# Squared-relu stages: the first hidden group goes by seven products instead of the plain product

## The chip, the cores and the metric

The kernel runs on one core of one Trainium2 chip. The metric is the device time of one execution in microseconds (us). Three runs of the kernel before gave 2464.03, 2461.25 and 2464.31 us, so the median is 2464.03. A run of the profiler is a fourth execution.

Engines are named as the profile names them: PE is the matrix engine (PEld its weight load), DVE the vector engine, ACT the scalar engine, POOL the GpSimd engine, SP the engine whose queue issues the DMAs.

## The reference, cut to what matters

The program is two blocks of two layers each: attention of four kinds and feed-forward stages, for 512 tokens of width 1024 in float32. The change is in the two squared-relu stages of the first block, `ffn0` and `ffn1`:

```
D_MODEL = 1024; SEQ = 512; D_FF = 4096
DEEPNORM_ALPHA = (2 * DEPTH) ** 0.25          # DEPTH = 2

def _sqrelu_mlp(x, w_up, w_down):
    return jnp.square(jax.nn.relu(x @ w_up)) @ w_down

for i in range(DEPTH):
    m = mla(x) if i == 0 else diff_attention(x)
    x = _layernorm(DEEPNORM_ALPHA * x + m, ln_mix_g[i], ln_mix_b[i])
    x = _layernorm(DEEPNORM_ALPHA * x + _sqrelu_mlp(x, ffn_w_up[i], ffn_w_down[i]), ln_ffn_g[i], ln_ffn_b[i])
```

The residual enters with the factor DEEPNORM_ALPHA = 1.414, called ALPHA in the kernel.

## The kernel before, in words

Every float32 operand of a product is split into a high part (rounded to `fp32r`) and a low part (the difference), and each product is three matmuls: high by high, high by low, low by high. For a weight matrix ACT makes the high part (`act_split`, `w_hi`, 128x2048) and POOL the low part (`split_low`, `w_lo`, four quarters of 128x512). Weights come in units of 1 MB. A unit lies in one of two slots of `w_raw`; its DMA may start when POOL is through with the unit two before it.

A squared-relu stage goes over 16 groups of 256 hidden columns. Group g has two units: `u<g>`, 256 columns of `w_up`, and `d<g>`, 256 rows of `w_down`. PE computes the two hidden blocks of `u<g>` (`up`, 48 matmuls of 128x512), ACT applies relu and square, and PE multiplies the result by `d<g>`. PE runs one group ahead: up 1, down 0, up 2, down 1, and so on.

Groups 1 to 13 (NR is 13) do the lower product by seven products instead of eight (`pe_relu_products`): the 512 tokens, the 256 hidden columns and the 1024 output columns are each cut in halves, which gives a 2x2 by 2x2 block product, and seven products of sums and differences of blocks (`RELU_ORDER`) replace the eight of the plain way. One product is 6 matmuls of 128x512, a group 42. What a group needs for that, in the order of its data:

- DVE makes sums and differences of the blocks of the weights, `weight_mixes`: three instructions, into `joined` and in place in `w_raw`. So it comes before the splits, and ACT's split of `d<g>` waits for it. ACT splits `joined` too (`joined_high`), and POOL makes its low part in three instructions (`joined_low`, `split_lo`).
- DVE makes sums and differences of the squared values, `mix`: three instructions; ACT makes their high part (`mixes_high`), DVE the low part (`mixes_low`). The unmixed blocks that two products take are `corners_high` and `corners_low`.
- Five of the seven products have PSUM banks that rotate (`RELU_BANKS`): DVE adds each to a sum in SBUF (`evict`), and a later product that takes the same bank waits for that. Two stay in their banks over all groups. At the end DVE adds the sums to the residual (`fold`).

Group 0 went by the plain product (`first_down`): 8 blocks of 6 matmuls, each added by DVE to the residual with the factor ALPHA (L2524). The last two groups are plain too (`pe_last_groups`).

The order of the work is written out by hand, engine by engine: `pe_relu_mlp`, `act_relu_mlp`, `dve_relu_mlp` and `relu_mlp` of `pool_program` and `sp_program` are the five programs of a stage, and each engine works through its own in order. Semaphores join them: `pe.wait_ge(*m.upto(name, n))` waits until event `name` has happened n times.

One piece of other work lies in `ffn0`: `dve_rope(m, dve, "diff", 2)` computes the rotary angles of the next attention stage, 8 instructions of 128x512 on DVE, each of which waits for the one before it (L2454 to L2460), followed by `act_rope` on ACT. `ffn1` has no such piece.

Of the kernel before, what the change touches and what calls it, by code (L numbers as in the profile page):

```python
# [27 lines left out]
NR = G1 - 3  # L28
PRODUCTS = 7
# [85 lines left out]
RELU_ACC = KC + len(FOLDS) + KC  # L115
# [122 lines left out]
def plan():  # L238
# [25 lines left out]
    def relu_mlp(t):  # L264
        for g in range(G1 + 1):
            if g < G1:
                unit(f"{t}.u{g}"), done(f"{t}.u{g}", 0, 1)
            if g:
                unit(f"{t}.d{g - 1}", 2 if 1 < g < NR + 2 else 1)
            if g == 1:  # L270
                done(f"{t}.d0", *range(KC))
            elif 1 < g < NR + 2:
                done(f"{t}.d{g - 1}", *range(PRODUCTS))
        last_two([f"{t}.d{G1 - 2}", f"{t}.d{G1 - 1}"])
# [231 lines left out]
def sp_program(m, sp):  # L506
# [89 lines left out]
    def relu_mlp(t, layer, beside):  # L596
# [3 lines left out]
        tall([f"{t}.d0"], down, [0])  # L600
# [135 lines left out]
def pool_program(m, pool):  # L736
# [52 lines left out]
    def relu_mlp(t):  # L789
        with pool.Fori(0, (NR - 1) // 2) as i:  # L790
            for e in range(2):
                gs = range(1 + e, NR, 2)
                n = INDEX[f"{t}.d{gs[0]}"]
                split_low(i * 4 + n, n % 2, 2048)
                joined_low(t, [g - 1 for g in gs], i)
# [3 lines left out]
        joined_low(t, [NR - 1])  # L799
# [132 lines left out]
def pe_last_groups(m, pe, t, groups, beside, beside_at):  # L932
# [633 lines left out]
def pe_relu_mlp(m, pe, t, beside, beside_at=7):  # L1566
# [73 lines left out]
def pe_relu_products(m, pe, t, gs, i=None):  # L1640
# [4 lines left out]
    def evicted(more):  # L1645
        pe.wait_ge(*m.upto(f"{t}_evicted", along(i, [ROTATING * (g - 1) + more for g in gs])))
# [552 lines left out]
def act_relu_mlp(m, act, t):  # L2199
# [711 lines left out]
def dve_relu_mlp(m, dve, t, norm, end):  # L2911
# [27 lines left out]
    def weight_mixes(gs, i=None):  # L2939
        names = [f"{t}.d{g}" for g in gs]  # L2940
        dve.wait_ge(*m.upto(f"w_landed{slot(names)}", along(i, [LANDED[INDEX[n]] for n in names])))
        if gs[0] > 1:
            dve.wait_ge(*m.upto(f"{t}_w_mix_lo", along(i, [3 * g - 3 for g in gs])))
        dve_weight_mixes(m, dve, t, names, along(i, [3 * g - 2 for g in gs]))

    def evict(gs, k, i=None):
# [5 lines left out]
        if gs[0] > 1:  # L2952
            dve.wait_ge(*m.upto(f"{t}_evicted", along(i, [ROTATING * (g - 2) + k + 1 for g in gs])))
        elif into:
            dve.wait_ge(*m.upto(f"{t}_acc", KC))
        if gs[0] == 1 and not into:
# [51 lines left out]
    end(by_tile(TAIL_ADDS, dve_last_groups(m, dve, t, G1, True)), folded_complete(KC))  # L3008
# [326 lines left out]
```

## Time and profile before

| | |
|---|---|
| three runs | 2464.03, 2461.25, 2464.31 us; median 2464.03 |
| profiled execution | 2461.31 us, its span 2459.5 us |
| PE | 2442.9 us busy, 99% of the span |
| DVE | 1472.4 us, 60% |
| POOL | 1315.2 us, 53% |
| ACT | 986.8 us, 40% |
| granted clock of PE | 0.999 of full speed over the span |

The span is from the first to the last instruction; 1.8 us of the execution lie around it. Matmuls are pipelined: the profile gives 389 ns for a matmul of 128x512, but the next starts before it ends, so what a matmul costs is read from start to start. In the timeline a row is one instruction or several alike in sequence ("x4"), with the start, the time and, in brackets, the idle time of the engine before it and what ended it.

### The profile page before, as it was taken

How to read it: one execution, taken by the hardware profiler on the slowest of the kernel's cores; microseconds unless marked ns; L12 is line 12 of the kernel's file. 1: busy time of each engine (PE TensorE's matmuls, PEld its weight loads, DVE VectorE, ACT ScalarE, POOL GpSimd, SP SyncE). 2: the span in 40 equal slices, each digit the busy share in tenths (PEclk: the TensorE clock that was granted, in tenths of full speed). 3: DMA queues.
4: the chain of work that ended last, by engine and by line, in shares of the span. 5: the costliest groups of instructions: out<-in, count | busy, mean ns of one | idle time of the engine just before them, and what ended most of it. 6: DMA issues, size and time to landing. Idle time of an engine off the chain costs nothing.

```text
span 2459.5 us, 32143 instructions
## 1 busy us (share of the span) xinstructions
PE 2442.9 (99%) x11945; PEld 2032.1 (83%) x11945; DVE 1472.4 (60%) x1973; ACT 986.8 (40%) x1352; POOL 1315.2 (53%) x957
## 2 busy tenths in 40 slices
PE   9999999999999999999999999999999999999998
PEld 8778888888888888888888888888888888888887
DVE  6657777786685677784334566666224133466667
ACT  4445444444565444444324333333332223433332
POOL 4224677754333677764423566665444443566664
PEclk9999999999999999999999999999999999999999
DMA  5212333332222233333221323333322322232222
GB/s 184 66 52 91 103 102 102 103 120 87 69 69 86 87 103 103 104 101 103 69 69 56 123 97 101 103 103 115 100 84 71 103 69 85 96 103 100 96 97 84
DMA packets 173705, 230.94 MB, mean 94 GB/s; under 512 B 11671, under 2 KB 128541, under 8 KB 173469
## 3 DMA queue, kind: packets, MB, share of 16 engines
q1 hardware_dynamic: 173596, 229.44, 28.4%
q8 instruction: 75, 1.23, 0.2%
q14 instruction: 34, 0.27, 0.0%
HBM read 227.32 MB, written 2.10 MB: 93 GB/s over the span
## 4 chain that ended last, share of the span: by engine, by line
PE 65%; issue 21%; POOL 12%; DVE 2%; DMA 0%; ACT 0%; POOLq 0%; SPq 0%; DVEq 0%; ACTq 0%
POOL w_lo L747 12%; PE banks L838 11%; PE banks L840 11%; PE banks L839 11%; PE banks L1636 6%; PE banks L1635 6%; PE banks L1634 6%; PE banks L849 1%; PE banks L851 1%; PE banks L850 1%; PE banks L1121 1%; PE banks L1142 1%; PE banks L1090 1%; PE banks L1077 1%; PE banks L1096 1%
## 5 line engine op out<-in xcount | busy, mean ns | idle before, releaser
L747 POOL TENSOR_TENSOR w_lo<-w_raw,w_hi 128x512 fp32r<-128x512 f32 (+1 forms) x820 | 1140.1, 1421 | 1125.0 <-ACT w_hi L1919 1115.1
L1919 ACT ACTIVATE w_hi<-w_raw 128x2048 fp32r<-128x2048 f32 x204 | 390.4, 1914 | 457.4 <-PE banks L1636 123.7
L838 PE MATMUL banks<-h_hi,w_hi 128*128 128x512 f32 x1448 | 567.5, 392 | 0.3 <-POOL w_lo L747 0.3
L840 PE MATMUL banks<-h_hi,w_lo 128*128 128x512 f32 x1448 | 563.6, 389 | 0.0
L839 PE MATMUL banks<-h_lo,w_hi 128*128 128x512 f32 x1448 | 563.5, 389 | 0.0
L838 PEld LDWEIGHTS banks<-h_hi,w_hi 128*128 128x128 f32 x1448 | 271.8, 188 | 62.5 <-issue 4.2
L839 PEld LDWEIGHTS banks<-h_lo,w_hi 128*128 128x128 f32 x1448 | 271.9, 188 | 56.9 <-issue 1.2
L840 PEld LDWEIGHTS banks<-h_hi,w_lo 128*128 128x128 f32 x1448 | 271.8, 188 | 56.8
L770 POOL TENSOR_TENSOR split_lo<-tokbuf,split_hi 128x512 fp32r<-128x512 f32 x132 | 176.5, 1366 | 0.0
L2526 DVE TENSOR_TENSOR x_residual<-x_residual,banks 128x512 f32<-128x512 f32 x103 | 69.9, 684 | 132.1 <-PE banks L851 85.7
L3019 DVE TENSOR_TENSOR work<-banks,work 128x512 f32<-128x512 f32 x44 | 30.4, 691 | 191.6 <-PE banks L840 191.6
L2959 DVE TENSOR_TENSOR x_residual<-x_residual,banks 128x1024 f32<-128x1024 f32 x52 | 63.3, 1217 | 134.0 <-PE banks L1636 134.0
L1634 PE MATMUL banks<-w_hi,act_hi 128*128 128x512 f32 x352 | 137.0, 389 | 0.0
L1636 PE MATMUL banks<-w_hi,act_lo 128*128 128x512 f32 x352 | 136.9, 389 | 0.0
L1635 PE MATMUL banks<-w_lo,act_hi 128*128 128x512 f32 x352 | 136.9, 389 | 0.0
L2223 ACT ACTIVATE act_hi<-work 128x1280 fp32r<-128x1280 f32 x26 | 33.2, 1277 | 208.7 <-DVE work L2933 208.7
L3061 DVE TENSOR_TENSOR work<-work,banks 128x1024 f32<-128x1024 f32 x80 | 97.7, 1221 | 18.8 <-PE banks L1636 9.9
L1634 PE MATMUL banks<-split_hi,act_hi 128*128 128x512 f32 x264 | 102.7, 389 | 0.0
L1635 PE MATMUL banks<-split_lo,act_hi 128*128 128x512 f32 x264 | 102.7, 389 | 0.0
L1636 PE MATMUL banks<-split_hi,act_lo 128*128 128x512 f32 x264 | 102.7, 389 | 0.0
L1763 PE MATMUL banks<-w_hi,h_hi 128*128 128x512 f32 x256 | 99.9, 390 | 0.0
L2627 DVE CUSTOM_DVE_ANT_0 work<-banks,consts 128x128 f32<-128x128 f32 (+3 forms) x128 | 57.4, 488 | 70.9 <-PE banks L1132 25.7
(329 smaller groups left out, 4722.3 us busy)
## 6 DMA issues: line engine op xcount, KB each, us to landing
w_raw<-in_ffn_w_in SPq DMA_DIRECT2D x44, 1024.0 KB, 5.1
w_raw<-in_ffn_w_up SPq DMA_DIRECT2D x32, 1024.0 KB, 5.3
w_raw<-in_ffn_w_down SPq DMA_DIRECT2D x52, 512.0 KB, 4.3
w_raw<-in_ret_w_in SPq DMA_DIRECT2D x24, 1024.0 KB, 5.2
w_raw<-in_ffn_w_out SPq DMA_DIRECT2D x36, 512.0 KB, 4.2
w_raw<-in_diff_w_qkv SPq DMA_DIRECT2D x12, 1024.0 KB, 5.1
w_raw<-in_fox_w_in SPq DMA_DIRECT2D x12, 1024.0 KB, 5.3
w_raw<-in_ret_w_out SPq DMA_DIRECT2D x8, 1024.0 KB, 5.0
```

The costliest lines, as they stand in the source:

```text
L747: nc.gpsimd.tensor_tensor(m.w_lo[:, sl, at], m.w_raw[:, sl, at], m.w_hi[:, sl, at].bitcast(F32), ALU.subtract)\
L770: nc.gpsimd.tensor_tensor(m.r_lo[:, at], m.joined[:, at], m.r_hi[:, at].bitcast(F32), ALU.subtract)\
L838: mm(out, hi, x[0][:, k, :], start=k == 0, stop=False)
L839: mm(out, hi, x[1][:, k, :], start=False, stop=False)
L840: last = mm(out, lo, x[0][:, k, :], start=False, stop=k == kc - 1)
L1634: mm(out, hi, w[0], start=begin, stop=False)
L1635: mm(out, hi, w[1], start=False, stop=False)
L1636: last = mm(out, lo, w[0], start=False, stop=end)
L1763: mm(out, hi, w[0][:, k, :], start=part == 0 and k == 0, stop=False)
L1919: m.nc.scalar.activation(m.w_hi[:, sl, 0:width], m.w_raw[:, sl, 0:width], ACT.Copy).then_inc(m.sem("w_hi_ready"), 1)
L2526: v.tensor_tensor(x, x, bank[:, :], ALU.add).then_inc(s(f"{t}_acc"), 1)
L3061: v.tensor_tensor(out, out, bank, ALU.add).then_inc(s(f"{t}_evicted"), 1)
```

## The change

Group 0 of both stages goes through the same program as groups 1 to 13. All counts of events shift by one group (NP is NR + 1). `first_down`, its eight blocks and their eight additions are gone. The residual is multiplied by ALPHA where something is first added to it: in quadrants (0, 0) and (1, 1) of the residual at the first evictions of the products that go straight there, in (0, 1) and (1, 0) at their first fold. The core of the diff:

```diff
@@ sp_program, relu_mlp
-        tall([f"{t}.d0"], down, [0])
+        in_blocks([f"{t}.d0"], down, 0)
@@ pool_program, relu_mlp
+        n = INDEX[f"{t}.d0"]
+        split_low(n, n % 2, 2048)
+        joined_low(t, [0])
+        split_low(n + 1, (n + 1) % 2, 2048)
         with pool.Fori(0, (NR - 1) // 2) as i:
@@ pe_relu_mlp
-            if gs[0] >= 3:
-                pe.wait_ge(*m.upto(f"{t}_evicted", along(i, [ROTATING * (g - 3) + ROTATING - 1 for g in gs])))
+            if gs[0] >= 2:
+                pe.wait_ge(*m.upto(f"{t}_evicted", along(i, [ROTATING * (g - 2) + ROTATING - 1 for g in gs])))
...
-    def first_down():
-        pe_weights(m, pe, [f"{t}.d0"])
-        pe.wait_ge(*m.upto(f"{t}_a_lo", 2))
-        for n in range(KC):
-            if n >= 4:
-                pe.wait_ge(*m.upto(f"{t}_acc", n - 3))
-            pe_tokens(m, b[4 + n % 4][:, :], weight(m, [f"{t}.d0"], 2048, 2),
-                      (m.act_hi[:, 0:2, :], m.act_lo[:, 0:2, :]), 2, n // 2, 512, 512 * (n % 2))\
-                .then_inc(m.sem("blocks_done"), 1)
-
     up([1])
-    first_down()
+    pe_relu_products(m, pe, t, [0])
     up([2])
@@ act_relu_mlp
-    for j in range(2):
-        relu([0], j), high(0, j)
-    act_split(m, act, [f"{t}.d0"])
-    relu([1], 0), relu([1], 1), corners_high([1])
-    act_split(m, act, [f"{t}.u2"])
-    mixes_high([1])
+    relu([0], 0), relu([0], 1), corners_high([0]), mixes_high([0])
+    step([0])
     if t == "ffn0":
@@ dve_relu_mlp, evict
-        if gs[0] == 1 and not into:
+        if gs[0] == 0 and into:
+            v.scalar_tensor_tensor(out=out, in0=out, scalar=ALPHA, in1=bank, op0=ALU.mult, op1=ALU.add).then_inc(s(f"{t}_evicted"), 1)
+        elif gs[0] == 0:
             v.tensor_copy(out, bank).then_inc(s(f"{t}_evicted"), 1)
@@ dve_relu_mlp, fold
+            if not earlier and q[0] != q[1]:
+                v.scalar_tensor_tensor(out=x, in0=x, scalar=ALPHA, in1=more, op0=ALU.mult, op1=ALU.add).then_inc(s(f"{t}_acc"), 1)
+            else:
+                v.tensor_tensor(x, x, more, ALU.add if sign > 0 else ALU.subtract).then_inc(s(f"{t}_acc"), 1)
@@ dve_relu_mlp
-    for j in range(2):
-        low(0, j)
+    dve.wait_ge(*m.upto(f"{norm}_done", TT))
+    weight_mixes([0])
+    corners_low([0])
+    for part in range(3):
+        mix([0], part)
+    mixes_low([0])
     if t == "ffn0":
         dve_rope(m, dve, "diff", 2)
-    dve.wait_ge(*m.upto(f"{norm}_done", TT))
-    for n in range(KC):
-        dve_add_block(m, dve, t, n, b[4 + n % 4], [f"{t}.d0"], n, None, None, True)
-        if n == 1:
-            corners_low([1])
-        elif n in (3, 5, 6):
-            mix([1], (3, 5, 6).index(n))
-    weight_mixes([1]), mixes_low([1])
+    step([0])
     step([1])
```

`step([0])` on ACT is: split `d0`, relu and square of the first block of group 1, `joined_high`, relu and square of the second block, `corners_high([1])`, split `u2`, `mixes_high([1])`. On DVE it is: evict two, `corners_low([1])`, evict two, three mixes of group 1, evict the fifth, `weight_mixes([1])`, `mixes_low([1])`.

DVE at the start of `ffn0`, before. L2534 is the low part of the stage's input, L2918 the low part of group 0's squares, L2454 to L2460 the angles, L2524 the additions to the residual:

```order
L2534 TENSOR_TENSOR h_lo<-banks,h_hi 128x2x256 [waits input_h_hi] x4
L2918 TENSOR_TENSOR act_lo<-work,act_hi 128x512 [waits relu_mlp_a_hi,relu_mlp_squared] x2
L2454 CAST work<-work 128x512 [waits consts_in,pos_in]
L2455 TENSOR_SCALAR work<-work,consts 128x512 [waits rope_rope_steps]
L2456 TENSOR_SCALAR work<-work 128x512 [waits rope_rope_steps]
L2457 TENSOR_SCALAR work<-work 128x512 [waits rope_rope_steps]
L2459 SCALAR_TENSOR_TENSOR work<-work 128x512 [waits rope_rope_steps] x3
L2460 TENSOR_SCALAR work<-work 128x512 [waits rope_rope_steps]
L2524 SCALAR_TENSOR_TENSOR x_residual<-x_residual,banks 128x512 [waits blocks_done,layernorm_done]
L2524 SCALAR_TENSOR_TENSOR x_residual<-x_residual,banks 128x512 [waits blocks_done]
```

The same place after. L2910 is `corners_low([0])`, the next three rows are the mixes of group 0, L2924 is `mixes_low([0])`, L2441 to L2447 are the angles, L2942 is the first eviction of group 0:

```order
L2910 TENSOR_TENSOR act_lo<-work,act_hi 128x2x256 [waits relu_mlp_a_hi]
L2916 TENSOR_TENSOR work<-work 128x512 [waits relu_mlp_squared]
L2918 TENSOR_TENSOR work<-work 128x512 [waits relu_mlp_squared]
L2920 TENSOR_TENSOR work<-work 128x256 [waits relu_mlp_squared]
L2924 TENSOR_TENSOR act_lo<-work,act_hi 128x1280 [waits relu_mlp_a_hi]
L2441 CAST work<-work 128x512 [waits consts_in,pos_in]
L2442 TENSOR_SCALAR work<-work,consts 128x512 [waits rope_rope_steps]
L2443 TENSOR_SCALAR work<-work 128x512 [waits rope_rope_steps]
L2444 TENSOR_SCALAR work<-work 128x512 [waits rope_rope_steps]
L2446 SCALAR_TENSOR_TENSOR work<-work 128x512 [waits rope_rope_steps] x3
L2447 TENSOR_SCALAR work<-work 128x512 [waits rope_rope_steps]
L2942 SCALAR_TENSOR_TENSOR x_residual<-x_residual,banks 128x2x512 [waits blocks_done]
```

The angles stood behind two short instructions; now they stand behind all of group 0's preparation, and directly ahead of the first eviction.

PE in the lower product of group 0 of `ffn0`, before; L849 to L851 are the plain product, six rows a block:

```order
L849 MATMUL banks<-w_hi,act_hi 128x512
L850 MATMUL banks<-w_lo,act_hi 128x512
L851 MATMUL banks<-w_hi,act_lo 128x512
L849 MATMUL banks<-w_hi,act_hi 128x512
L850 MATMUL banks<-w_lo,act_hi 128x512
L851 MATMUL banks<-w_hi,act_lo 128x512
L849 MATMUL banks<-w_hi,act_hi 128x512
L850 MATMUL banks<-w_lo,act_hi 128x512
L851 MATMUL banks<-w_hi,act_lo 128x512
L849 MATMUL banks<-w_hi,act_hi 128x512 [waits relu_mlp_acc]
```

The same place after; L1627 to L1629 are the products, and the fourth of them begins with the row that waits for `relu_mlp_evicted`:

```order
L1627 MATMUL banks<-w_hi,act_hi 128x512
L1628 MATMUL banks<-w_lo,act_hi 128x512
L1629 MATMUL banks<-w_hi,act_lo 128x512
L1627 MATMUL banks<-w_hi,act_hi 128x512 [waits relu_mlp_evicted,w_lo_ready]
L1628 MATMUL banks<-w_lo,act_hi 128x512
L1629 MATMUL banks<-w_hi,act_lo 128x512
L1627 MATMUL banks<-w_hi,act_hi 128x512
L1628 MATMUL banks<-w_lo,act_hi 128x512
L1629 MATMUL banks<-w_hi,act_lo 128x512
L1627 MATMUL banks<-split_hi,act_hi 128x512 [waits relu_mlp_evicted,relu_mlp_w_mix_lo]
```

The fourth product takes the banks of the first, so it waits for the eviction of the first; the plain product had four banks and waited for an addition from its fifth block on.

POOL at the start of `ffn0`, before: the low parts of `u1`, `d0` and `u2`, then the loop:

```order
L747 TENSOR_TENSOR w_lo<-w_raw,w_hi 128x512 [waits w_hi_ready]
L747 TENSOR_TENSOR w_lo<-w_raw,w_hi 128x512 x3
L747 TENSOR_TENSOR w_lo<-w_raw,w_hi 128x512 [waits w_hi_ready]
L747 TENSOR_TENSOR w_lo<-w_raw,w_hi 128x512 x3
L747 TENSOR_TENSOR w_lo<-w_raw,w_hi 128x512 [waits w_hi_ready]
L747 TENSOR_TENSOR w_lo<-w_raw,w_hi 128x512 x3
L790 UNCONDITIONAL_BRANCH
L790 ISA
```

The same place after: `u1`, `d0`, the joined weights, `u2`:

```order
L746 TENSOR_TENSOR w_lo<-w_raw,w_hi 128x512 [waits w_hi_ready]
L746 TENSOR_TENSOR w_lo<-w_raw,w_hi 128x512 x3
L746 TENSOR_TENSOR w_lo<-w_raw,w_hi 128x512 [waits w_hi_ready]
L746 TENSOR_TENSOR w_lo<-w_raw,w_hi 128x512 x3
L769 TENSOR_TENSOR split_lo<-tokbuf,split_hi 128x512 [waits relu_mlp_w_mix_hi]
L769 TENSOR_TENSOR split_lo<-tokbuf,split_hi 128x512 x2
L746 TENSOR_TENSOR w_lo<-w_raw,w_hi 128x512 [waits w_hi_ready]
L746 TENSOR_TENSOR w_lo<-w_raw,w_hi 128x512 x3
```

Three instructions that write `split_lo` now stand between the low part of `d0` and that of `u2`.

## Rows read from the trace of the kernel before

**Rows 1.** The page's part 1: busy us, share of the span, instructions, by engine
```profile
PE 2442.9 (99%) x11945; PEld 2032.1 (83%) x11945; DVE 1472.4 (60%) x1973; ACT 986.8 (40%) x1352; POOL 1315.2 (53%) x957
```

**Rows 2.** Waits of PE: line <- releaser, total us, times, longest
```profile
PE banks L874 <- DVE tokbuf L2548: 3.2, 3, 2.1
```

**Rows 3.** Timeline of PE, first groups: start, us, instruction
```profile
223.57 0.39 PE L849 MATMUL banks<-w_hi,act_hi 128*128 128x512 f32 x1
...
234.46 0.39 PE L838 MATMUL banks<-h_hi,w_hi 128*128 128x512 f32 x1
...
793.98 0.39 PE L849 MATMUL banks<-w_hi,act_hi 128*128 128x512 f32 x1
```

**Rows 4.** Timeline of ACT, 212 to 236 us
```profile
214.16 0.63 ACT L2213 ACTIVATE act_hi<-work 128x512 fp32r<-128x512 f32 x1
214.70 1.90 ACT L1919 ACTIVATE w_hi<-w_raw 128x2048 fp32r<-128x2048 f32 x1
...
234.66 1.28 ACT L2223 ACTIVATE act_hi<-work 128x1280 fp32r<-128x1280 f32 x1 [7.15 <-DVE work L2933]
```

**Rows 5.** Timeline of DVE, 205 to 262 us, operations of a group
```profile
206.73 2.48 DVE L2534 TENSOR_TENSOR h_lo<-banks,h_hi 128x512 fp32r<-128x512 f32 x4 [1.16 <-ACT h_hi L1968]
212.97 0.69 DVE L2918 TENSOR_TENSOR act_lo<-work,act_hi 128x512 fp32r<-128x512 f32 x1 [3.76 <-ACT act_hi L2213]
...
232.54 1.15 DVE L2931 TENSOR_TENSOR work<-work 128x512 f32<-128x512 f32 x1
...
234.21 0.41 DVE L2933 TENSOR_TENSOR work<-work 128x256 f32<-128x256 f32 x1
...
235.26 1.22 DVE L2905 TENSOR_TENSOR tokbuf<-w_raw 128x1024 f32<-128x1024 f32 x1
...
238.13 1.49 DVE L2937 TENSOR_TENSOR act_lo<-work,act_hi 128x1280 fp32r<-128x1280 f32 x1
246.90 1.22 DVE L2959 TENSOR_TENSOR x_residual<-x_residual,banks 128x1024 f32<-128x1024 f32 x1 [7.28 <-PE banks L1636]
```

**Rows 6.** Timeline of DVE, the angles of the second attention stage
```profile
215.51 0.42 DVE L2454 CAST work<-work 128x512 f32<-128x512 int32 x1
...
216.95 1.40 DVE L2457 TENSOR_SCALAR work<-work 128x512 f32<-128x512 f32 x1
218.38 5.06 DVE L2459 SCALAR_TENSOR_TENSOR work<-work 128x512 f32<-128x512 f32 x3
223.48 0.43 DVE L2460 TENSOR_SCALAR work<-work 128x512 f32<-128x512 f32 x1
225.21 0.69 DVE L2524 SCALAR_TENSOR_TENSOR x_residual<-x_residual,banks 128x512 f32<-128x512 f32 x1 [1.30 <-PE banks L851]
```

**Rows 7.** Timeline of DVE, the angles of the first attention stage
```profile
18.83 1.39 DVE L2455 TENSOR_SCALAR work<-work,consts 128x512 f32<-128x512 f32 x1
...
23.12 3.12 DVE L2459 SCALAR_TENSOR_TENSOR work<-work 128x512 f32<-128x512 f32 x3
```

**Rows 8.** Timeline of POOL, 205 to 262 us
```profile
216.68 6.21 POOL L747 TENSOR_TENSOR w_lo<-w_raw,w_hi 128x512 fp32r<-128x512 f32 x4 [6.22 <-ACT w_hi L1919]
...
246.13 3.81 POOL L770 TENSOR_TENSOR split_lo<-tokbuf,split_hi 128x512 fp32r<-128x512 f32 x3
```

**Rows 9.** Timeline of POOL, 10 to 60 us
```profile
18.46 5.77 POOL L747 TENSOR_TENSOR w_lo<-w_raw,w_hi 128x512 fp32r<-128x512 f32 x4 [3.17 <-ACT w_hi L1919]
```

**Rows 10.** Timeline of the DMA queue: issue of the first lower matrix
```profile
200.04 0.37 SPq L519 DMA_DIRECT2D w_raw<-in_ffn_w_down  x1
```

**Rows 11.** Timeline of PE, its last matmul
```profile
2451.99 0.39 PE L851 MATMUL banks<-w_hi,act_lo 128*128 128x512 f32 x1
```

**Rows 12.** Busy time by stretch, with the granted clock (PEclk)
```profile
2454.00:2456.00 2.00, 0.00 (x0) 0.00 (x0) 1.93 (x3) 0.91 (x2) 0.03 (x1) 0.98 0.04 14
```

**Rows 13.** Timeline of PE, its first matmuls and the same kind later
```profile
1.06 4.21 PE L1025 MATMUL banks<-ones 128*128 128x128 f32 x18 [1.06 <-DVE eps L2467]
...
13.23 1.91 PE L1000 MATMUL banks<-consts,x_residual 128*128 128x128 f32 x16
```

More of the change, by code:

```diff
@@ L28 @@
 NR = G1 - 3
+NP = NR + 1
 PRODUCTS = 7
@@ L114 @@
 RELU_FOLDED = {bank: max(n for n, fold in enumerate(RELU_FOLDS) if fold[1] == product) + 1 for product, bank in RESIDENT.items()}
-RELU_ACC = KC + len(FOLDS) + KC
+RELU_ACC = len(FOLDS) + KC
 def folded_complete(before=0):
@@ L268, in relu_mlp @@
             if g:
[L269 to L272, printed above, removed]
+                unit(f"{t}.d{g - 1}", 2 if g < NR + 2 else 1)
+            if 0 < g < NR + 2:
                 done(f"{t}.d{g - 1}", *range(PRODUCTS))
@@ L794, in relu_mlp @@
                 split_low(i * 4 + n, n % 2, 2048)
-                joined_low(t, [g - 1 for g in gs], i)
+                joined_low(t, gs, i)
                 split_low(i * 4 + n + 1, (n + 1) % 2, 2048)
@@ L798, in relu_mlp @@
         split_low(n, n % 2, 2048)
-        joined_low(t, [NR - 1])
+        joined_low(t, [NR])
     def last_down(name):
@@ L804, in last_down @@
         return n + 1
-    plain(first_plain + 1, INDEX["ffn0.d1"])
+    plain(first_plain + 1, INDEX["ffn0.d0"])
     relu_mlp("ffn0")
     plain(INDEX[f"ffn0.u{G1 - 1}"], INDEX[f"ffn0.d{G1 - 1}"])
-    plain(last_down(f"ffn0.d{G1 - 1}"), INDEX["ffn1.d1"])
+    plain(last_down(f"ffn0.d{G1 - 1}"), INDEX["ffn1.d0"])
     relu_mlp("ffn1")
@@ L945, in pe_last_groups @@
         if (which, n) == (0, 0):
-            pe.wait_ge(*m.upto(f"{t}_evicted", PRODUCTS * NS if groups == G2 else ROTATING * NR))
+            pe.wait_ge(*m.upto(f"{t}_evicted", PRODUCTS * NS if groups == G2 else ROTATING * NP))
         if (which, n) == (0, 4):
@@ L1645, in evicted @@
     def evicted(more):
-        pe.wait_ge(*m.upto(f"{t}_evicted", along(i, [ROTATING * (g - 1) + more for g in gs])))
+        pe.wait_ge(*m.upto(f"{t}_evicted", along(i, [ROTATING * g + more for g in gs])))
     def read(more):
@@ L1655, in pe_relu_products @@
         else:
-            pe.wait_ge(*m.upto(f"{t}_w_mix_lo", along(i, [3 * g + n - 6 for g in gs])))
-        if n == 0 and gs[0] > 1:
+            pe.wait_ge(*m.upto(f"{t}_w_mix_lo", along(i, [3 * g + n - 3 for g in gs])))
+        if n == 0 and gs[0]:
             evicted(0)
@@ L1662, in pe_relu_products @@
             evicted(RELU_ROTATING.index(max(k for k in range(n) if RELU_BANKS[k] == RELU_BANKS[n])) + 1)
-        elif product in RESIDENT and gs[0] == 1:
-            pe.wait_ge(*m.upto(f"{t}_acc", KC))
         resident = product in RESIDENT
-        pe_product(m, operands[product], RELU_BANKS[n], not resident or gs[0] == 1, not resident or gs[-1] == NR,
+        pe_product(m, operands[product], RELU_BANKS[n], not resident or gs[0] == 0, not resident or gs[-1] == NR,
                    (lambda: read(4)) if n == 1 else None)
@@ L2893, in add @@
     def add(n):
-        before = len(FOLDS) + KC * (groups == G1)
+        before = len(FOLDS)
         dve_add_block(m, dve, t, n, m.bank[TAIL_BANK[n]], [f"{t}.d{groups - 1}"], n, None, None, False, sums, before)
@@ L2941, in weight_mixes @@
         dve.wait_ge(*m.upto(f"w_landed{slot(names)}", along(i, [LANDED[INDEX[n]] for n in names])))
-        if gs[0] > 1:
-            dve.wait_ge(*m.upto(f"{t}_w_mix_lo", along(i, [3 * g - 3 for g in gs])))
-        dve_weight_mixes(m, dve, t, names, along(i, [3 * g - 2 for g in gs]))
+        if gs[0]:
+            dve.wait_ge(*m.upto(f"{t}_w_mix_lo", along(i, [3 * g for g in gs])))
+        dve_weight_mixes(m, dve, t, names, along(i, [3 * g + 1 for g in gs]))
     def evict(gs, k, i=None):
@@ L2951, in evict @@
         dve.wait_ge(*m.upto("blocks_done", block_done(i, [f"{t}.d{g}" for g in gs], n)))
[L2952 to L2955, printed above, removed]
-        if gs[0] == 1 and not into:
+        if gs[0]:
+            dve.wait_ge(*m.upto(f"{t}_evicted", along(i, [ROTATING * (g - 1) + k + 1 for g in gs])))
+        if gs[0] == 0 and into:
+            v.scalar_tensor_tensor(out=out, in0=out, scalar=ALPHA, in1=bank, op0=ALU.mult, op1=ALU.add).then_inc(s(f"{t}_evicted"), 1)
+        elif gs[0] == 0:
             v.tensor_copy(out, bank).then_inc(s(f"{t}_evicted"), 1)
@@ L3007, in dve_relu_mlp @@
     fold(8, len(FOLDS))
-    end(by_tile(TAIL_ADDS, dve_last_groups(m, dve, t, G1, True)), folded_complete(KC))
+    end(by_tile(TAIL_ADDS, dve_last_groups(m, dve, t, G1, True)), folded_complete())
 def dve_swiglu(m, dve, t, end):
```

17 lines of the change are left out of this document (8 added, 9 removed).

## The prediction

> **What bounds the kernel now.** First the page's busy line: PE 2442.9 us of 2459.5, 99%; no other engine is over 60% [rows 1]. Then the waits of PE: the largest is 3.2 us in all, 2.1 at once [rows 2]. So PE never waits long, a matmul saved is time saved, and a wait put on PE is time lost one for one. Third the timelines at the start of `ffn0`, because the change lies there and in the same place of `ffn1`.
>
> **What it removes.** From the first matmul of the plain product at 223.57 to the first of `u2` at 234.46 are 48 matmuls in 10.89 us, 0.227 us each, without a gap [rows 3]. The seven products of the other groups are 42 of the same shape. So each stage saves 6 x 0.227 = 1.36 us on PE, two stages 2.72 us. That is the whole gain: 0.11%.
>
> **What it adds ahead of the first product.** Before, PE needed of group 0 only a copy, a subtraction and the split weights. Now there is a chain, which I date with the rows of `ffn0`.
> - DVE mixes the weights of `d0` behind the low part of the input, which ends at 206.73 + 2.48 = 209.2; their DMA was issued at 200.04 [rows 5, 10]. Three instructions take 238.13 - 235.26 = 2.9 us [rows 5], up to 213 if POOL, at work on `u1`, holds them back. Hidden: the squares are not there before 214.16.
> - ACT makes the corners' high part where it made the copy of the second square, 214.16 + 0.63 = 214.8 [rows 4]. DVE: low part of the corners 0.69, two mixes of 512 columns at 0.69 (the row with POOL idle, as it is here; a busy POOL gave 1.15), one of 256 at 0.41 [rows 5]: 217.3. ACT, high part of the mixes, 1.28 [rows 4]: 218.7. DVE, their low part, 1.49 [rows 5]: 220.2.
> - ACT splits `d0` only behind its mixes, 1.90 us to 220.6 instead of 216.6 [rows 4]. POOL starts its quarters at 220.7. It did four in 6.21, 1.55 each, beside a busy DVE [rows 8]. PE takes them from 223.57 on, one per product of 6 x 0.227 = 1.36 us: they come at 222.3, 223.8, 225.4, 226.9, and are wanted at 223.6, 224.9, 226.3, 227.7. Hidden, by 0.8 us at the least.
>
> So the first three products run on time, and the fourth is due at 223.57 + 18 x 0.227 = 227.65.
>
> **The wait that it adds.** The fourth product takes the banks of the first and waits for the first eviction. In the order of DVE the eight instructions of the angles stand directly ahead of it. Before, they filled the time from 215.51 to 223.91, under the matmuls of `u1`, and DVE then still had 1.30 us to wait for PE [rows 6]. Now they start at 220.2, when POOL has just begun a run of 11 instructions (`d0` 4, joined 3, `u2` 4) that lasts some 16 us. Beside a busy POOL a tensor_scalar took 1.40 us instead of 0.43 (start to start 1.43), and three scalar_tensor_tensor 5.10 instead of some 3 x 0.69 [rows 6 to 9]; the two that were timed before POOL's start at 216.68 were short. Now: the cast 0.45, three at 1.43, 5.10, and the last, which found POOL idle before, 1.40: 11.2 us, so 231.4. First eviction, 1.22 [rows 5]: 232.7. PE waits 232.7 - 227.65 = 5.0 us.
>
> Queued on DVE behind the angles: evictions two to five. Two to four end at 233.9, then the corners of group 1 (up to 1.7), 236.8 and 238.0; the fifth product starts at 234.1, the seventh at 236.8, `u2` at 238.1. They just keep up, within 0.1 us. Queued on PE: everything.
>
> **Other additions**, all beside PE. DVE trades eight additions of 0.69 and two of the old low parts for five evictions of 1.22 and the mixes. In `fold` two instructions change their operation and keep size and inputs: nothing. SP issues two DMAs of 512 KB in place of one, at 200 us [rows 10], 9 us ahead of their use; what stands behind them in the queue waits for the layernorm: nothing. POOL gets `split_lo`, 3.81 us [rows 8], ahead of `u2`: the first quarter of `u2` comes at 220.7 + 8 x 1.55 = 233.1; PE wants it at 238.1, in `ffn1` at 233.1 of this clock, where POOL has little beside it and is nearer 5.04/4, 2 us early. The DMA of `d1` waits for the low part of `d0`, 226.9 instead of 222.9 [rows 8], and is wanted on DVE only at 241. Then weight mixes to 244, ACT 1.90, first quarter 247.4; PE comes at 238.1 + 10.9 = 249.0.
>
> **`ffn1`** has no angles. Its product starts at 793.98 [rows 3], so all times are 570.4 later. The first eviction ends at 225.1 + 1.2 = 226.3 on the clock of `ffn0`, 1.3 before it is wanted. The tightest place is group 1: if the mixes are held back, weight mixes to 239.7, ACT to 241.6, first quarter 243.0, wanted 244.0. It keeps its 1.36.
>
> **Sum.** +5.0 - 1.36 - 1.36 = +2.3 us. Against the profiled execution, 2461.31, that is 2463.6. That execution lies with the lowest of the three runs, 2.7 below their median 2464.03; the median moves by the same to 2466.3, which is my forecast.
>
> **Bounds of the wait.** Below: if the angles take the 8.40 us that they took before, it is 220.2 + 8.4 + 1.2 - 227.65 = 2.2. If POOL did not matter (0.42, 4 x 0.43, 3 x 0.69, some gaps: 4.5), the eviction ends at 225.9 and there is none. Above: the cast held back too, 0.97, and a mix at 1.15, 0.46: 6.4. I take 5.0, since three tensor_scalar and five scalar_tensor_tensor with POOL busy all show the long time.
>
> The Trainium skill (GPSIMD Engine Reference, section 8, Key points) says that POOL shares its SBUF interfaces with the vector engine and contends with instructions in a 2-port mode or with two SBUF inputs. By that rule an eviction, whose second input is a bank, is not held back; the trace agrees, 1.22 us at 246.90 with POOL at work [rows 5, 8]. For the last of the angles, never timed beside POOL, rule and row part: by its row the wait would be 4.0, by the rule 5.0.
>
> **Rivals.**
> 1. PE's clock falls in the wait. The last matmul of the program starts at 2451.99, and the granted clock of 2454 to 2456 is 0.98, so it went from 2.4 to 1.2 GHz at about 2455.9, 3.9 us after the start of the last matmul [rows 11, 12]. A wait of 5.0 can reach that; the waits of before, 2.1 at most, don't. The price: the first 18 matmuls of the program took 4.21 us, 0.234 each, against 16 in 1.91, 0.119, later [rows 13]: 2.1 us lost. Place: the fourth product of `ffn0`. Sum +4.4: 2468.4. It is slower than before beyond 0.2% once wait and clock cost over 7.6 together. Against it: the clock was down from the program's start there, and may return sooner from a short fall.
> The Trainium skill (TensorE: Matmul & The Clock Gate, section on HAM oscillation) has the engine start cold again after a long gap between groups of matmuls; by that this rival is the forecast, with 2468.4.
> 2. A shorter wait: the angles take as long as before. -2.72 + 2.2 = -0.5: 2463.5. For it, the one row of 8.40 us; against it, half of that ran beside an idle POOL.
> 3. No wait: the change gives its 2.72: 2461.3. It needs the first eviction before 227.65, DVE free at 226.4.
> 4. A second wait: group 1's weights are late. Six two-input instructions of DVE stand in their chain; each held back costs up to 1.0, and the cover is 1.0 us in `ffn1` and 1.6 in `ffn0`. Three of them in each stage: some 3 us more, 2469.5.
>
> **How the numbers follow.** Forecast 0.45, rival 1 0.24, rival 2 0.12, rival 3 0.10, rival 4 0.09. A measurement of this kernel tells about 0.2%, 4.9 us, from no change. The forecast, with 4.0 to 6.4 us of wait, is 2465.3 to 2467.7, and a median may fall with the lower or the upper runs, 1.5 either way. The range reaches to rivals 3 and 4: 2460 to 2470. Slower by over 0.2%: half of rival 4, two fifths of rival 1, a little of the forecast: 0.18. Faster: a fifth of rival 3 and something for what I don't see: 0.04. Within: 0.78.
>
> **What would show it.** PE in `ffn0` between the third and the fourth product idle for 4 to 6 us, released by DVE; the last tensor_scalar of the angles at 1.4 us; in `ffn1` no such gap; 12 fewer matmuls; the granted clock of the 10 us behind the gap tells rival 1. Without a gap, or with one in `ffn1` too, the working is wrong.

## The result, and the profile after

The changed kernel takes 2468.11 us (median of 15 runs, 2466.00 to 2469.09); the kernel before, in the 15 runs beside them, 2462.85 (2460.99 to 2464.31). The ratio is 1.0019, with a 95% interval of 1.0013 to 1.0026: 4.7 us slower, 3.2 to 6.4. The forecast was +2.3. In later runs (after2 below) the ratio was 1.0020 (1.0011 to 1.0029). Fastest against fastest it is 2466.00 - 2460.99 = 5.0 us. An interval of a ratio is given in brackets throughout; 0.0010 of it is 2.5 us.

The profiled execution took 2466.00 us, its span 2464.2, 4.7 more than before, with 11933 matmuls, 12 fewer. The first wait of PE in the waits view (who waits, for whom; idle us in all, how often, the longest) is new, and the longest had been 2.1 us [rows 2]:

```profile
PE banks L1627 <- DVE x_residual L2942: 4.6, 1, 4.6
```

L1627 is a product, L2942 the first eviction. The timeline of PE at the same places as [rows 3], with the fourth product at 232.08; lines 841 and 1627 here are 838 and 1634 of before, and the first product stood at L849 then:

```profile
223.20 0.39 PE L1627 MATMUL banks<-w_hi,act_hi 128*128 128x512 f32 x1
...
227.05 0.39 PE L1629 MATMUL banks<-w_hi,act_lo 128*128 128x512 f32 x1
232.08 0.77 PE L1627 MATMUL banks<-w_hi,act_hi 128*128 128x512 f32 x1 [4.64 <-DVE x_residual L2942]
232.64 0.63 PE L1628 MATMUL banks<-w_lo,act_hi 128*128 128x512 f32 x1
...
238.16 0.40 PE L1629 MATMUL banks<-split_hi,act_lo 128*128 128x512 f32 x1
...
240.44 0.39 PE L841 MATMUL banks<-h_hi,w_hi 128*128 128x512 f32 x1
...
800.05 0.39 PE L1627 MATMUL banks<-w_hi,act_hi 128*128 128x512 f32 x1
...
809.57 0.39 PE L841 MATMUL banks<-h_hi,w_hi 128*128 128x512 f32 x1
```

- The fourth product was due 0.227 after 227.05, at 227.28, and began at 232.08: a wait of 4.8 us from start to start (4.6 of idle time behind the modelled end of the last matmul).
- Behind it the matmuls take 0.63 us and start 0.43 apart (13 steps from 232.64 to 238.16), where they took 0.39 and started 0.227 apart. 14 matmuls fill 232.08 to 238.16, 6.08 us instead of 3.18: 2.9 us lost.
- From the first product to `u2` it is 17.24 us, 6.35 more than the 10.89 of before. In `ffn1` it is 809.57 - 800.05 = 9.52, 1.37 less. The sum is +5.0; the stretch ahead of `ffn0`'s first product was 0.37 us shorter in this execution, which leaves 4.6; the span grew by 4.7.

Busy time by stretch, the columns as in [rows 12] (stretch, its length, busy time of PE, PEld, DVE, ACT, POOL, granted clock, DMA share, GB/s):

```profile
230.00:232.00 2.00, 0.00 (x0) 0.00 (x0) 2.00 (x3) 0.00 (x0) 2.00 (x3) 0.82 0.09 32
232.00:234.00 2.00, 1.92 (x5) 1.56 (x6) 1.71 (x2) 0.00 (x0) 2.00 (x2) 0.50 0.00 0
...
238.00:240.00 2.00, 2.00 (x10) 1.61 (x10) 2.00 (x4) 0.00 (x0) 0.00 (x0) 0.97 0.99 322
```

The granted clock is 1.00 to about 231.3 (which makes 0.82 over the first two us), then 0.50, that is 1.2 GHz, to about 238.1. It fell while PE waited, 4.2 us after the start of its last matmul, and it stayed down for the first six us of the work behind the wait.

DVE there, to be read against [rows 5 and 6]: L2924 is the low part of the mixes, L2441 to L2447 the angles, L2942 the first eviction.

```profile
218.03 1.49 DVE L2924 TENSOR_TENSOR act_lo<-work,act_hi 128x1280 fp32r<-128x1280 f32 x1 [1.34 <-ACT act_hi L2214]
219.44 0.42 DVE L2441 CAST work<-work 128x512 f32<-128x512 int32 x1
219.89 1.56 DVE L2442 TENSOR_SCALAR work<-work,consts 128x512 f32<-128x512 f32 x1
...
224.36 5.04 DVE L2446 SCALAR_TENSOR_TENSOR work<-work 128x512 f32<-128x512 f32 x3
229.44 1.37 DVE L2447 TENSOR_SCALAR work<-work 128x512 f32<-128x512 f32 x1
230.72 1.21 DVE L2942 SCALAR_TENSOR_TENSOR x_residual<-x_residual,banks 128x1024 f32<-128x1024 f32 x1
```

The angles run from 219.44 to 230.81, 11.4 us, where they had run 8.4. The cast, ahead of POOL's start, took 0.42 us; the tensor_scalar behind it took 1.56, where it had taken 0.49 before POOL's start in the trace of before. POOL began at 219.88 and had no pause: L769 answers to the row of `split_lo` in [rows 8].

```profile
219.88 5.61 POOL L746 TENSOR_TENSOR w_lo<-w_raw,w_hi 128x512 fp32r<-128x512 f32 x4 [8.75 <-ACT w_hi L1910]
225.44 5.08 POOL L769 TENSOR_TENSOR split_lo<-tokbuf,split_hi 128x512 fp32r<-128x512 f32 x3
```

### The profile page after: what moved, and what is told of

Read it like the earlier page. It is cut to its first block, busy times and chain, and to the rows that moved or that the text cites. A ratio compares the mean times of both kernels' runs of the same rounds, so it can differ in the third digit from the quotient of the medians.

```text
span 2464.2 us, 32143 instructions
## 1 busy us (share of the span) xinstructions
PE 2443.6 (99%) x11933; PEld 2032.4 (82%) x11933; DVE 1486.7 (60%) x1979; ACT 990.0 (40%) x1354; POOL 1327.8 (54%) x963
## 2 busy tenths in 40 slices
DMA packets 174248, 230.94 MB, mean 94 GB/s; under 512 B 11702, under 2 KB 128572, under 8 KB 174012
## 4 chain that ended last, share of the span: by engine, by line
PE 64%; issue 21%; POOL 12%; DVE 2%; ACT 0%; POOLq 0%; DVEq 0%; ACTq 0%
POOL w_lo L746 12%; PE banks L841 11%; PE banks L842 11%; PE banks L843 11%; PE banks L1627 6%; PE banks L1628 6%; PE banks L1629 6%; PE banks L852 1%; PE banks L853 1%; PE banks L854 1%; PE banks L1124 1%; PE banks L1145 1%; PE banks L1093 1%; PE banks L1080 1%; PE banks L1099 1%
## 5 line engine op out<-in xcount | busy, mean ns | idle before, releaser
L769 POOL TENSOR_TENSOR split_lo<-tokbuf,split_hi 128x512 fp32r<-128x512 f32 x138 | 187.2, 1389 | 0.0
L1627 PE MATMUL banks<-w_hi,act_hi 128*128 128x512 f32 x368 | 143.8, 391 | 4.6 <-DVE x_residual L2942 4.6
L1629 PE MATMUL banks<-w_hi,act_lo 128*128 128x512 f32 x368 | 143.6, 390 | 0.0
L1628 PE MATMUL banks<-w_lo,act_hi 128*128 128x512 f32 x368 | 143.6, 390 | 0.0
L3048 DVE TENSOR_TENSOR work<-work,banks 128x1024 f32<-128x1024 f32 x80 | 97.7, 1222 | 18.7 <-PE banks L1629 9.9
L1627 PE MATMUL banks<-split_hi,act_hi 128*128 128x512 f32 x276 | 108.1, 392 | 0.0
L1628 PE MATMUL banks<-split_lo,act_hi 128*128 128x512 f32 x276 | 108.0, 391 | 0.0
L1629 PE MATMUL banks<-split_hi,act_lo 128*128 128x512 f32 x276 | 107.8, 391 | 0.0
L2946 DVE TENSOR_TENSOR work<-work,banks 128x1024 f32<-128x1024 f32 x78 | 94.9, 1217 | 8.7 <-PE banks L1629 3.0
```

Of the source, the lines that this page charges most:

```text
L769: nc.gpsimd.tensor_tensor(m.r_lo[:, at], m.joined[:, at], m.r_hi[:, at].bitcast(F32), ALU.subtract)\
L1627: mm(out, hi, w[0], start=begin, stop=False)
L1628: mm(out, hi, w[1], start=False, stop=False)
L1629: last = mm(out, lo, w[0], start=False, stop=end)
L2946: v.tensor_tensor(out, out, bank, ALU.add).then_inc(s(f"{t}_evicted"), 1)
L3048: v.tensor_tensor(out, out, bank, ALU.add).then_inc(s(f"{t}_evicted"), 1)
```

## The experiments

All are edits of the changed kernel. A is the place behind `weight_mixes([0])`, B the place ahead of `mixes_low([0])`, C the place behind it, where the changed kernel has all eight instructions. For each, the stretch on PE from the first product of `ffn0` to `u2` tells the wait and the clock; without either it is 9.52 us.

**Keep PE at work in the wait (e_warm).**

```diff
@@ pe_relu_products, behind the third product of ffn0's group 0
+        for k in range(18):
+            m.nc.tensor.matmul(m.bank[6][:, :], operands[product][0][0][:, 0:P], operands[product][1][0], start=True, stop=True)
```

> The changed kernel with 18 extra matmuls of 128x512 put on PE between the third and the fourth product of ffn0's group 0, into a bank that is still free; their results are overwritten. They take 18 x 0.227 = 4.1 us of the 4.8 us that PE waits there. My theory (the cost is the wait of 4.8 us and, behind it, 2.9 us in which PE ran at half clock because it had been idle): the wait for the eviction ends where it did, but the granted clock stays at 1.0, so this runs 2.9 us under the changed kernel: about +2.0 us against the kernel before, +0.08%. Rival (the clock fell for another reason, such as what DVE, POOL and the DMA do at that time): the clock falls all the same, +4.9 us, +0.20%.

2466.25 us (2463.45 to 2468.01), ratio 1.0013 (1.0003 to 1.0022). In its profile the fourth product starts as late as ever, at 232.30, just behind the end of the first eviction (230.94 + 1.21 = 232.15). The view names POOL as its releaser, whose instruction ended at about the same time. But the clock stays up. PE first (L1628 to L1630 here are L1627 to L1629 of the changed kernel, L1665 are the extra matmuls), then the eviction, then the stretches:

```profile
223.36 0.39 PE L1628 MATMUL banks<-w_hi,act_hi 128*128 128x512 f32 x1
...
227.44 4.24 PE L1665 MATMUL banks<-w_hi,act_hi 128*128 128x512 f32 x18
232.30 0.47 PE L1628 MATMUL banks<-w_hi,act_hi 128*128 128x512 f32 x1 [0.62 <-POOL w_lo L747]
...
237.83 0.39 PE L842 MATMUL banks<-h_hi,w_hi 128*128 128x512 f32 x1
```

```profile
230.94 1.21 DVE L2949 SCALAR_TENSOR_TENSOR x_residual<-x_residual,banks 128x1024 f32<-128x1024 f32 x1
```

```profile
230.00:232.00 2.00, 1.68 (x8) 1.06 (x6) 2.00 (x2) 0.00 (x0) 2.00 (x2) 1.00 0.17 66
232.00:234.00 2.00, 1.70 (x8) 1.45 (x9) 2.00 (x4) 0.00 (x0) 2.00 (x3) 1.00 0.00 0
```

223.36 to 237.83 is 14.47 us, 2.77 less than in the changed kernel: the half clock is gone, the wait is whole (14.47 - 9.52 = 4.95). So the clock fell because PE was idle, and not by what DVE, POOL or the DMA did. The whole kernel alone would not tell: it says +3.2 by the ratio, and its interval, +0.7 to +5.4, holds the +2.0 expected and the rival's +4.9. The fastest execution of 11 is 2463.45, 2.5 over the fastest of before beside it. What decides is the timeline.

**A wait of half the length (e_two).**

```diff
     weight_mixes([0])
+    if t == "ffn0":
+        dve_rope_part(m, dve, "diff", 2, 0, 2)
     corners_low([0])
...
     mixes_low([0])
     if t == "ffn0":
-        dve_rope(m, dve, "diff", 2)
+        dve_rope_part(m, dve, "diff", 2, 2, 8)
```

`dve_rope_part` issues the instructions from `first` to `end` of `dve_rope`, each with the same wait ahead of it.

> The changed kernel with the first two of the eight instructions of the angles put before the corners of group 0, where DVE is idle for 1.6 us; the other six stay. My theory: the six take 2.0 us less (0.45 and 1.56 in the trace of the changed kernel), so PE waits 2.8 us; that is shorter than the idle time at which the clock fell, so no half clock. +2.8 - 2.7 = +0.1 us, 0.00%. Rival (any wait of some us costs the clock): +2.8 - 2.7 + 2.9 = +3.0 us, +0.12%.

2463.14 us (2460.73 to 2465.42), ratio 1.0002 (0.9993 to 1.0011).

```profile
223.68 0.39 PE L1627 MATMUL banks<-w_hi,act_hi 128*128 128x512 f32 x1
...
229.75 0.47 PE L1627 MATMUL banks<-w_hi,act_hi 128*128 128x512 f32 x1 [1.83 <-DVE x_residual L2962]
...
235.32 0.39 PE L841 MATMUL banks<-h_hi,w_hi 128*128 128x512 f32 x1
```

```profile
226.00:230.00 4.00, 2.17 (x10) 1.54 (x9) 3.97 (x4) 1.62 (x1) 4.00 (x4) 1.00 0.49 132
```

The wait is 229.75 - 227.76 = 2.0 us and not 2.8, because the tensor_scalar that now comes first ran before POOL's start, in 0.42 us. The clock does not fall. By the trace 2.0 us lost against 2.7 saved would be -0.7; the whole kernel says +0.5 (-1.7 to +2.7), which holds that and not the rival's +3.0.

**No wait (e_best).** Instructions 0 to 3 at A, 4 and 5 at B, 6 and 7 at C.

```diff
     weight_mixes([0])
+    if t == "ffn0":
+        dve_rope_part(m, dve, "diff", 2, 0, 4)
     corners_low([0])
     for part in range(3):
         mix([0], part)
+    if t == "ffn0":
+        dve_rope_part(m, dve, "diff", 2, 4, 6)
     mixes_low([0])
     if t == "ffn0":
-        dve_rope(m, dve, "diff", 2)
+        dve_rope_part(m, dve, "diff", 2, 6, 8)
```

> The changed kernel with the angles in three pieces: four instructions before the corners of group 0, two before the low part of the mixes, two behind it. My theory: DVE is free for the first eviction at about 223.5, PE waits nowhere, and what is left is the saving of the 12 matmuls: -2.7 us, -0.11%. Rival (seven products also cost something elsewhere, in the next groups, the fold or ffn1): the time stays above -1 us.

2460.10 us (2458.55 to 2461.69), ratio 0.9989 (0.9980 to 0.9998): faster than both kernels, as expected. DVE, the pieces of the angles and the first eviction:

```profile
213.08 0.41 DVE L2454 CAST work<-work 128x512 f32<-128x512 int32 x1
...
214.50 0.43 DVE L2457 TENSOR_SCALAR work<-work 128x512 f32<-128x512 f32 x1
...
216.99 1.41 DVE L2459 SCALAR_TENSOR_TENSOR work<-work 128x512 f32<-128x512 f32 x2
...
220.54 1.40 DVE L2460 TENSOR_SCALAR work<-work 128x512 f32<-128x512 f32 x1
225.10 1.22 DVE L2962 SCALAR_TENSOR_TENSOR x_residual<-x_residual,banks 128x1024 f32<-128x1024 f32 x1 [3.15 <-PE banks L1629]
```

DVE now waits for the product (to 225.10) and not PE for DVE; the row in which PE waited for the first eviction is not in its waits view. PE takes 9.52 us from the first product to `u2`:

```profile
223.54 0.39 PE L1627 MATMUL banks<-w_hi,act_hi 128*128 128x512 f32 x1
...
233.06 0.39 PE L841 MATMUL banks<-h_hi,w_hi 128*128 128x512 f32 x1
```

**All angles early (e_all).**

```diff
     weight_mixes([0])
+    if t == "ffn0":
+        dve_rope_part(m, dve, "diff", 2, 0, 8)
     corners_low([0])
...
     mixes_low([0])
-    if t == "ffn0":
-        dve_rope(m, dve, "diff", 2)
```

> The changed kernel with all eight instructions of the angles before the corners of group 0. POOL is idle there. My theory (beside POOL the eight took 11.2 us, beside an idle POOL they take 4.5): they end at 217.3, the mixes and with them ACT's split of d0 come 2.7 us later, the first quarter of its low part at about 224.0 where PE wants it at 223.2; PE waits 0.8 to 1.2 us there, and nowhere else. -2.7 + 1.0 = -1.7 us, -0.07%. Rival (the eight take 11 us wherever they stand, by their waits on one another): the squares' mixes come 9 us late and PE waits some 7 us, with the clock falling: +7 us.

2461.43 us (2459.71 to 2462.95), ratio 0.9995 (0.9986 to 1.0004), which is -1.2 us where -1.7 was expected; the interval, -3.4 to +1.0, holds both, and not the rival's +7.

```profile
212.80 0.41 DVE L2454 CAST work<-work 128x512 f32<-128x512 int32 x1
...
214.70 2.14 DVE L2459 SCALAR_TENSOR_TENSOR work<-work 128x512 f32<-128x512 f32 x3
216.87 0.43 DVE L2460 TENSOR_SCALAR work<-work 128x512 f32<-128x512 f32 x1
```

```profile
224.06 0.47 PE L1627 MATMUL banks<-w_hi,act_hi 128*128 128x512 f32 x1 [0.63 <-POOL w_lo L746]
```

The same eight instructions, with the same waits on one another, take 212.80 to 217.30, 4.5 us instead of 11.4, so it is not their waits on one another that lengthened them. What differs is POOL, idle here from 211.2 to 222.6. No run changed POOL alone, but in each trace the times go from short to long with POOL's start. The wait is now the one expected, at the first product, 224.06 instead of 223.27 (0.227 behind the matmul before it), released by POOL.

**The eviction just in time (e_tight).** As e_best, with nothing at B and instructions 4 to 7 at C:

```diff
-    if t == "ffn0":
-        dve_rope_part(m, dve, "diff", 2, 4, 6)
     mixes_low([0])
     if t == "ffn0":
-        dve_rope_part(m, dve, "diff", 2, 6, 8)
+        dve_rope_part(m, dve, "diff", 2, 4, 8)
```

> The changed kernel with the first four instructions of the angles before the corners of group 0 and the last four behind the mixes, directly ahead of the first eviction. My theory (what counts is only whether the first eviction ends before PE wants the bank): the four end at about 225.9, the eviction at 227.1, PE wants it at 227.3; no wait, -2.7 us as with three pieces. Rival (DVE late by itself costs, through the later evictions and the next group): -1.5 us or worse.

2460.02 us (2458.35 to 2461.36), ratio 0.9989 (0.9980 to 0.9998). PE is 9.52 us from the first product to `u2`:

```profile
223.37 0.39 PE L1627 MATMUL banks<-w_hi,act_hi 128*128 128x512 f32 x1
...
227.45 0.39 PE L1627 MATMUL banks<-w_hi,act_hi 128*128 128x512 f32 x1
...
232.89 0.39 PE L841 MATMUL banks<-h_hi,w_hi 128*128 128x512 f32 x1
```

```profile
225.10 1.21 DVE L2962 SCALAR_TENSOR_TENSOR x_residual<-x_residual,banks 128x1024 f32<-128x1024 f32 x1
```

The eviction starts at 225.10, right behind the angles, and ends at 226.3; the fourth product began at 227.45, on time (18 matmuls of 0.227 us behind the first). So one us was to spare and PE lost nothing. The angles ended 0.7 us sooner than expected, and the eviction came only 0.2 us later behind the first product than in e_best (1.73 us instead of 1.56), so the case of an eviction that ends only just in time was not reached.

**The changed kernel again (after2).**

> The changed kernel itself, on the same chip as the next three. My theory: +5.0 us on its fastest executions against the fastest of before (4.8 wait, 2.9 half clock, 2.7 saved), and in its profile the granted clock at 0.50 in the six us behind the wait. Rival (the clock falls there only in some executions): its fastest executions lie 2 us above those of before.

2467.86 us (2465.65 to 2469.78), ratio 1.0020 (1.0011 to 1.0029). The fastest execution is 4.5 us over the fastest of before beside it, 2461.11 (+5.0 expected). The profile has the same wait, 4.8 us, and the same fall: 4.1 us after the start of the last matmul, 2.9 us lost.

```profile
230.00:232.00 2.00, 0.00 (x0) 0.00 (x0) 2.00 (x2) 0.00 (x0) 2.00 (x2) 0.86 0.24 93
...
238.00:240.00 2.00, 2.00 (x10) 1.62 (x9) 2.00 (x3) 0.00 (x0) 0.00 (x0) 0.94 0.96 293
```

So the fall is not a matter of some executions. All of the 26 timed runs of the changed kernel lie above 2465.6, all 75 of before below 2464.4; with a fall in only some, the lowest would have reached 2463 (2461 + 4.8 - 2.7).

**A longer wait (e_long).**

```diff
     if t == "ffn0":
+        for n in range(2):
+            v.scalar_tensor_tensor(out=m.turns, in0=m.x[:, n, 0:512], scalar=1.0, in1=m.x[:, n, 512:1024], op0=ALU.mult, op1=ALU.add)\
+                .then_inc(s("extra"), 1)
+            dve.wait_ge(*m.upto("extra", n + 1))
         dve_rope(m, dve, "diff", 2)
```

> The changed kernel with two more instructions of 128x512 with two SBUF inputs on DVE ahead of the angles of ffn0. Beside POOL each takes 1.7 us, the first less where POOL has not begun. My theory (a fall of the clock costs once, not in proportion to the wait): the wait grows by 2.4 to 3.4 us to some 7.7, and the clock still costs about 3: +3 us against the changed kernel. Rival (the half clock lasts as long as the wait did or longer): +4.5 us or more against the changed kernel.

2471.83 us (5 runs, 2469.67 to 2474.62), ratio 1.0037 (1.0023 to 1.0051), 4.0 us over the changed kernel beside it.

```profile
223.27 0.39 PE L1627 MATMUL banks<-w_hi,act_hi 128*128 128x512 f32 x1
...
235.33 0.77 PE L1627 MATMUL banks<-w_hi,act_hi 128*128 128x512 f32 x1 [7.82 <-DVE x_residual L2942]
...
243.50 0.39 PE L841 MATMUL banks<-h_hi,w_hi 128*128 128x512 f32 x1
```

```profile
230.00:232.00 2.00, 0.00 (x0) 0.00 (x0) 1.97 (x2) 0.00 (x0) 2.00 (x2) 0.67 0.31 120
...
240.00:242.00 2.00, 2.00 (x8) 1.56 (x8) 1.18 (x2) 0.00 (x0) 0.00 (x0) 0.77 0.62 215
```

The clock fell at about 230.7 and came back at about 240.9. On PE the theory holds: the wait is 235.33 - 227.35 = 8.0 us, and 223.27 to 243.50 is 20.23, 3.0 more than in the changed kernel: 3.2 more of wait, 0.2 less of half clock (2.7 instead of 2.9). The whole kernel says +4.0 with only 5 runs. The two profiled executions differ by more, 2470.5 - 2464.2 = 6.3 us of span: that of e_long has two more falls of the clock, in the fox stage, with up to 3.4 us lost in them, and that of the changed kernel has none (the last section tells how they are read). The 1 us between the medians is probably such falls too, unequally often in 5 and 11 runs; that isn't shown.

**Extra matmuls in the fox stage (e_fox).** On e_best:

```diff
@@ pe_input_turn, ahead of the second half's tiles
+    if half and t == "fox":
+        fill = weight(m, ["fox.q0"], 2048, KC)[0]
+        for n in range(16):
+            nc.tensor.matmul(b[4][:, 0:256], fill[:, n % KC, 0:P], m.h_hi[:, n % KC, 0:256], start=True, stop=True)
```

> The kernel with the angles in three pieces, and 16 extra matmuls of 128x256 on PE at the start of the fox stage, where it waits 2.1 us for DVE; their results are overwritten. In several traces, not in all, the granted clock falls there. My theory (that is what parts the executions of every kernel into groups 1.5 and 3 us apart): fewer executions in the upper groups, the median 1 to 1.5 us under that of the kernel with three pieces, the fastest no faster. Rival (the groups come from elsewhere): the same spread, and up to 0.2 us more for the extra matmuls.

2459.95 us (2458.35 to 2461.30), ratio 0.9986 (0.9977 to 0.9995). The median moved by 0.1 against e_tight beside it and the spread is the same 3 us. My theory asked for 1 to 1.5 us, and it is not borne out: either these extra matmuls do not take the falls away, or the spread comes from elsewhere. The last section takes it up.

## Why the prediction came out as it did

Direction and place were right, the size was half of the measured one, and the likeliest case was not the one that happened. The measured median lies within the range of 2460 to 2470, and so near the forecast in part by luck, as the last point of this list shows.

- **What is saved**: 1.36 us a stage. Measured 1.37 in both (10.89 to 9.52: `ffn1`, and e_best in `ffn0`). Right.
- **The chain ahead of the first product**: low part of the mixes done at 220.2; measured 219.5, with the mix at 0.69 as chosen. The weights hidden: right, no wait at the first three products. The cover was thicker than worked out. POOL began at 219.88 and not 220.7 and took 5.6 us for its four quarters and not 6.2, so the first came 1.9 us ahead of the first product and the last 1.8 ahead of the fourth, where the prediction had 1.3 and 0.8. e_all agrees: with POOL 2.7 us later, PE waits 0.8.
- **The wait**: 5.0 forecast, 4.8 measured. The last of the angles took 1.37 us beside POOL and not the 0.43 of its row of before, when POOL was idle. The Trainium skill (GPSIMD Engine Reference, section 8, Key points) names such contention for instructions of the vector engine in a 2-port mode or with two SBUF inputs. The trace agrees for the three with two inputs, 5.04 us beside POOL and 2.14 without (e_all); it shows the same of the tensor_scalar, which has one, and doesn't show its mode. Angles 11.2 forecast, 11.4 measured, 4.5 without POOL.
- **The step that failed** is the one that the sum did not contain: that a wait on PE is time lost "one for one". It was rival 1, with a chance of 0.24 and a price of 2.1. The clock fell within the wait and cost 2.9, so the sum is +4.8 + 2.9 - 2.7 = +5.0. The trace of before had it: its clock fell 3.9 us after the start of the last matmul [rows 11, 12], and 5.0 is more than that. I gave it 0.24, against 0.45 for the same wait without a fall. What I held against it, that the clock may return sooner from a short fall, bears on the price and not on whether it comes, and it did not return sooner: it stayed down for 6.0 us of work. e_warm removes the fall and leaves the wait, e_two has the shorter wait and no fall, e_long the longer wait and the same fall. The Trainium skill (TensorE: Matmul & The Clock Gate, section on HAM oscillation) has the engine start cold again after a long gap between groups of matmuls. The trace agrees, with the granted clock at 0.50 behind a wait of 4.8 us.
- **Its price** was taken from the program's first 18 matmuls, small ones, 2.1 us [rows 13]. Measured: 2.9 (14 matmuls), 2.8 (e_warm against it), 2.7 (e_long). That those first 18 ran at half clock was read from their time alone; the granted clock of the trace stands at 1.00 there.
- **Queued behind the angles**: evictions two to four were to keep up within 0.1 us. They did. With PE at half clock DVE even waited 1.3 us for PE ahead of the third and the fourth. In e_warm, at full clock, the second, third and fourth ended 0.5, 1.3 and 1.3 us before PE went on to the fifth product, the seventh and `u2`, all of which started on time. The corners of group 1 took 0.7 us and not up to 1.7, so the cover was thicker here too.
- **Rivals 2 to 4**: no second wait came, in `ffn0` or `ffn1`. Rival 3, no wait, is what e_best and e_tight make: -2.7 expected, -2.7 by their ratio (-4.9 to -0.5).
- **The base**: the forecast of 2466.3 stood on the median of three runs, 2464.03. The median of 15 is 2462.85, 1.2 lower. That the result lies only 1.8 over the forecast is luck: the base was too high by 1.2, and the change itself was missed by 2.4 to 3.0 (+2.3 against +4.7 by the ratio, +5.3 by the medians).

## What to carry to other kernels

An instruction block that was free in one place of an engine's order need not be free in another: ask which engine it now runs beside, and which wait stands behind it. On a PE-bound kernel price a new wait in two steps, its length and, if it is about as long as the idle time at which the trace's own clock falls, the half-speed stretch behind it. A block of small instructions that the stage itself does not need can be cut up and laid into the gaps that the timeline shows: here that turned +4.7 us into -2.7.

## What the runs showed of the hardware that was not expected

- The granted clock stayed down longer than the idle time was past its fall: in the changed kernel it fell 0.8 us before PE went on and came back 6.0 us later; in e_long it fell some 4.7 us before and came back 5.6 us later. Counted from the start of the last matmul before the wait, it fell after 4.2 us (4.1 in after2) and after 3.6 in e_long.
- In some executions the granted clock also falls at the start of the fox stage, where PE waits at most 2.1 us at once and runs short matmuls between. The profile of e_two has it, here in two stretches, that of before has not, as the last line shows:

```profile
1120.00:1130.00 10.00, 10.00 (x66) 8.98 (x65) 4.48 (x8) 3.57 (x5) 0.00 (x0) 0.83 0.52 159
...
1140.00:1150.00 10.00, 10.00 (x77) 10.00 (x77) 3.95 (x11) 4.44 (x7) 4.97 (x4) 0.87 0.03 8
```

```profile
1140.00:1150.00 10.00, 10.00 (x87) 10.00 (x87) 3.90 (x11) 4.73 (x7) 5.00 (x4) 1.00 0.04 5
```

The clock of all ten profiled executions, read in stretches of 4 us, shows what goes with the spread of every kernel. While PE has work and outside the wait in `ffn0`, it falls only between 1116 and 1160 us, and each fall costs PE up to 1.7 us. Five executions have none there (before, after, after2, e_tight, e_fox), and they lie at most 0.6 us above the fastest timed execution of their kernel. e_best has one and lies 1.5 above; e_two, e_all, e_warm and e_long have two and lie 2.6 to 3.0 above. The one of e_best:

```profile
1110.00:1120.00 10.00, 7.93 (x55) 7.76 (x54) 7.78 (x7) 3.04 (x7) 5.41 (x3) 0.83 0.49 154
```

The timed executions of before lie in groups near 2461.1, 2462.7 and 2463.9, steps of 1.2 to 1.6. That these groups are executions with no, one and two falls is inferred from the ten traces; e_fox has the same groups, so its extra matmuls don't seem to prevent the falls, though no slower execution of it was profiled. Why the clock falls there in one execution and not in another stays open. A change of a few us has to be read from the stage in which it lies, not from two whole executions.
